# The RWKV inverse by odd rows and columns, two heads on the halves of the array

## What was changed

In the changed kernel the two heads of a pair are laid beside each other by chunk ([chunk, head, token]), and a level multiplies only the odd rows and columns:

- `lx` takes as weights only the odd columns of the triangle (64 of them), for head 0 into output partitions 0 to 63 and for head 1 into 64 to 127. For levels 4 and 5 POOL gathers those columns beforehand (two copies a pair, `k.LC`, behind `invert_blocks`); for level 6 they are the second half of the triangle.
- One DVE multiply masks both heads (level 6: a copy). The two DVE adds into the even columns stay apart, one after the other.
- For levels 5 and 6, ACT first gathers the odd columns of both heads (`x_odd`, a new instruction and a new wait); 4 transposes and one ACT copy then serve both heads. The last transposes are done by halves of the chunks, both heads together.
- `xm` multiplies 64 rows by 128 columns, the heads in turn on the row halves.
- The blocks' DRAM tensors are skewed, so that all 64 diagonal blocks have one stride: one DMA reads them, one writes the inverses, one the transposed inverses of the 32 odd blocks. The read-back takes three DMAs, the transposed one half as large into `k.diag`. All but the block DMAs now move in runs of 512 bytes. That is 7 DMAs a pair.
- SP newly waits, ahead of the read-back into the single buffer `k.diag`, for level 4's `xm` of pair j-1; POOL newly waits for `lx` of pair j-1 before it overwrites `k.LC`.
- `INVERT` falls from 14 to 11 steps. W and A lie on the two partition halves of one tile, so their two products use different row halves.

```
     def invert(j):
+        for lv in range(SEED, LEVELS):
+            if lv > SEED:
+                pe.wait_ge(*s.inv.at((j, lv - 1)))
...
+            if lv < LEVELS - 1:
+                pe.wait_ge(*s.l_odd.at((j, lv)))
+            out = take(k, ("lx", j, lv), s.mx, (j, lv))
+            for t in range(NB):
+                for u in range(2):
+                    left = k.LC[lv][:, t, u, :] if lv < LEVELS - 1 else LT[:, t, u, HD:P]
+                    mm = pe.matmul(out[HD * u:HD * u + HD, t * HD:t * HD + HD], left, even(IX[:, t, u, :], lv), start=True, stop=True)
+            yield
+            if lv > SEED:
+                pe.wait_ge(*s.x_odd.at((j, lv)))
+                for t in range(NB):
+                    mm = pe.transpose(out[:, t * P:t * P + P], k.XO[:, t, :, :].rearrange("p u t -> p (u t)"), c("ident"))
+            yield
+            outs = [take(k, ("xm", j, lv, u), s.inv, (j, lv, u)) for u in range(2)]
+            pe.wait_ge(*s.mx.at((j, lv)))
+            if lv > SEED:
+                pe.wait_ge(*s.xt.at((j, lv)))
+            for t in range(NB):
+                for u in range(2):
+                    hs = slice(HD * u, HD * u + HD)
+                    mm = pe.matmul(outs[u][:, t * HD:t * HD + HD], k.XC[lv > SEED][hs, t, :], k.MX[hs, t, :], start=True, stop=True)
+            yield
...
+        pe.matmul(w[:, :], k.W2[0:HD, js], k.TWA[0:HD, :], start=True, stop=True)
+        pe.matmul(a[:, :], k.W2[HD:P, js], k.TWA[HD:P, :], start=True, stop=True).then_inc(*s.lora.tick(j))
...
+                act.wait_ge(*s.inv.at((j, lv - 1)))
+                act.activation(put_odd(k.XO[:, :, :, :], lv), odd(k.IX[j % 2], lv), ACT.Copy).then_inc(*s.x_odd.tick((j, lv)))
...
         invert_blocks(k, j)
+        for lv in range(SEED, LEVELS - 1):
+            if j:
+                pool.wait_ge(*s.lx.at((j - 1, lv)))
+            pool.tensor_copy(put_odd(k.LC[lv], lv), odd(k.LT[j % 2], lv)).then_inc(*s.l_odd.tick((j, lv)))
...
+        sp.dma_start(matrices("triangles"), triangles(k.LT[j % 2])).then_inc(*s.l_out.tick(j))
...
+        sp.dma_start(square(k.LB), blocks("triangles", 0)).then_inc(*s.l_blocks.tick(j))
...
+        sp.dma_start(blocks("inverses", 0), square(k.XB)).then_inc(*s.x_blocks.tick())
+        sp.dma_start(blocks("odd_inverses_t", BASE), square(k.ZB[1:HD:2, :])).then_inc(*s.x_blocks.tick(j))
...
+        sp.dma_start(triangles(k.IX[j % 2]), matrices("inverses")).then_inc(*s.x_start.tick())
+        if j:
+            sp.wait_ge(*s.xm.at((j - 1, SEED)))
+        for u in range(2):
+            rows = matrices("odd_inverses_t").rearrange("r (c u) t -> u r c t", u=2)[u]
+            sp.dma_start(k.XC[0][HD * u:HD * u + HD, :, :], rows).then_inc(*s.x_start.tick(*([j] if u else [])))
```

More of the change, by code:

```diff
@@ L1566, in rwkv_sync @@
             *k.s.low_loaded.tick(*(["all"] if n == 2 else [])))
-    for n, name in enumerate(("inverses", "inverses_t")):
-        k.sp.dma_start(k.io[name], k.io["zeros"]).then_inc(*k.s.zeroed.tick(*(["all"] if n else [])))
+    for n, (name, rows, step) in enumerate((("inverses", HD, 1), ("odd_inverses_t", HD // 2, 2))):
+        k.sp.dma_start(k.io[name], k.io["zeros"][0:rows, 0:BASE * P + step * BASE]).then_inc(*k.s.zeroed.tick(*(["all"] if n else [])))
     k.sp.wait_ge(*k.s.x.at((mlp_stage, KT - 1)))
@@ L1579, in low_wa_tensor @@
             pe.wait_ge(*s.mixed.at((c, j)))
-            pe.matmul(out[0:HD, :], k.WA[:, j, at:at + HD], mixed(k, (c, j))[:, :], start=(j == 0),
+            pe.matmul(out[at:at + HD, :], k.WA[:, j, at:at + HD], mixed(k, (c, j))[:, :], start=(j == 0),
                       stop=(j == KT - 1)).then_inc(*s.low.tick((c, j)))
@@ L1729, in rwkv_scalar @@
             was, low = low, low + 4 * low_steps(g, k0)
-            for c, end, out, fn in ((W_, 8, k.TW, ACT.Tanh), (A_, 16, k.TA, ACT.Copy)):
+            for c, end, rows, fn in ((W_, 8, slice(0, HD), ACT.Tanh), (A_, 16, slice(HD, P), ACT.Copy)):
                 if was < end <= low:
                     act.wait_ge(*s.low.at((c, KT - 1)))
-                    act.activation(out[:, :], k.bank["low", c][0:HD, :], fn).then_inc(*s.low_act.tick(c))
+                    act.activation(k.TWA[rows, :], k.bank["low", c][rows, :], fn).then_inc(*s.low_act.tick(c))
             if (g, k0) == (1, 0):
@@ L1955, in states @@
+        for half in range(2):
+            out = take(k, ("xt", j, LEVELS, half), s.xt, (j, LEVELS, half))
+            pe.wait_ge(*s.inv.at((j, LEVELS - 1)))
+            for t in range(2):
+                for u in range(2):
+                    mm = pe.transpose(out[:, (2 * t + u) * P:(2 * t + u) * P + P], IX[:, 2 * half + t, u, :], c("ident"))
+            mm.then_inc(*s.x_turned.tick((j, LEVELS, half)))
+            yield
     def states(j):
@@ L2313, in core_sync, with matrices, blocks @@
     sp, s = k.sp, k.s
[L2314 to L2321 removed]
+    def matrices(name):
+        flat = k.io[name].rearrange("(n b) x -> n (b x)", n=2 * NB)
+        rows = flat.shape[1] // P - 1
+        return flat[:, 0:rows * P].rearrange("n (r t) -> r n t", t=P)
+    def blocks(name, first):
+        return k.io[name][:, first:first + BASE * P].rearrange("q (r t) -> q r t", t=P)[:, :, 0:BASE]
+    square = lambda ap: ap.rearrange("q (r t) -> q r t", t=BASE)
+    triangles = lambda ap: ap.rearrange("p c u t -> p (c u) t")
     sp.wait_ge(*s.zeroed.at("all"))
@@ L2329, in core_sync @@
             sp.wait_ge(*s.based.at(j - 1))
-        for b in range(P // BASE):
-            sp.dma_start(blocks(k.LB, b), diagonal("triangles", b)).then_inc(*s.l_blocks.tick(*([j] if b == P // BASE - 1 else [])))
+        sp.dma_start(square(k.LB), blocks("triangles", 0)).then_inc(*s.l_blocks.tick(j))
         sp.wait_ge(*s.based.at(j))
@@ L3041, in program @@
     io["x_kept"] = nc.dram_tensor("x_kept", [P, KT, T], F32).ap()
-    for name in ("triangles", "inverses", "inverses_t"):
-        io[name] = nc.dram_tensor(name, [P, 2 * T], F32).ap()
+    for name, blocks, step in (("triangles", HD, 1), ("inverses", HD, 1), ("odd_inverses_t", HD // 2, 2)):
+        io[name] = nc.dram_tensor(name, [blocks, BASE * P + step * BASE], F32).ap()
     io["out"] = nc.dram_tensor("out", _OUT, F32, kind="ExternalOutput").ap()
```

156 lines of the change are left out of this document (66 added, 90 removed).

## The program it belongs to

```
def step(state, inp):
    r_t, w_t, k_t, v_t, kk_t, b_t = inp
    sa = jnp.einsum('bhvk,bhk->bhv', state, -kk_t)
    state = (state * w_t[:, :, None, :] + sa[..., None] * b_t[:, :, None, :]
             + v_t[..., None] * k_t[:, :, None, :])
    y = jnp.einsum('bhvk,bhk->bhv', state, r_t)
    return state, y
```

## Baseline

| what | value |
|---|---|
| median of 3 runs | 2740.37 us (2735.52 to 2743.35) |
| the profiled execution, its own time | 2742.55 us |
| its span, first to last instruction | 2741.2 us |
| mean granted TensorE clock | 0.946 |
| PE busy over the span | 2534.0 us, 92% |
| POOL / DVE / ACT busy | 1047.7 / 1026.9 / 843.8 us |
| first product of the inverse of pair 0 (L1935) | at 903.93 us |
| RWKV core, from the first decay product to the output's first product | about 849 to 1218 us |

### One profiled run, no edit

The page is one execution under the profiler, slowest core; times in us unless marked ns, Lnnn a source line. Parts: engine busy times, 40 slices in busy tenths (PEclk is TensorE's granted clock), DMA queues, the critical chain, the costliest instruction groups (busy, mean ns, idle before and its releaser), DMA issues.

```text
span 2741.2 us, 30181 instructions
## 1 busy us (share of the span) xinstructions
PE 2534.0 (92%) x12066; PEld 1992.0 (73%) x12066; DVE 1026.9 (37%) x1688; ACT 843.8 (31%) x1239; POOL 1047.7 (38%) x576
## 2 busy tenths in 40 slices
PE   8989999998997799989999998999969977899997
PEld 5656788886564788847888877888848756688885
DVE  3673420316624465435312233212253553421224
ACT  3354431422232132333422332212232262322221
POOL 5576344442233221213444433444444413344441
PEclk9999999999997699989999999999979988899998
DMA  4211223224111211121233222223222202123320
GB/s 146 62 32 32 93 93 106 92 94 152 62 56 36 53 53 53 44 77 62 92 101 99 92 92 77 93 95 105 77 68 89 81 16 67 57 93 101 99 88 35
DMA packets 154579, 213.45 MB, mean 78 GB/s; under 512 B 35637, under 2 KB 82186, under 8 KB 154154
## 3 DMA queue, kind: packets, MB, share of 16 engines
q1 hardware_dynamic: 153184, 208.53, 23.9%
q10 hardware_dynamic: 1258, 3.01, 0.4%
HBM read 202.08 MB, written 10.49 MB: 78 GB/s over the span
## 4 chain that ended last, share of the span: by engine, by line
PE 80%; DVE 10%; ACT 3%; issue 3%; POOL 2%; DMA 1%; SPq 0%; ACTq 0%; DVEq 0%; POOLq 0%
PE bank L519 22%; PE bank L520 22%; PE bank L521 22%; PE bank L1935 2%; PE bank L1951 2%; DVE h_lo L616 1%; PE bank L1899 1%; DVE score L913 1%; POOL prob L1035 1%; DVE top L910 1%; PE bank L1940 1%; DVE ssq L648 1%; ACT scratch L633 1%; DVE scratch L1505 1%; PE bank L689 1%
## 5 line engine op out<-in xcount | busy, mean ns | idle before, releaser
L502 POOL TENSOR_TENSOR w_lo<-raw,w_hi 128x2048 fp32r<-128x2048 f32 (+2 forms) x174 | 789.8, 4540 | 1283.9 <-ACT w_hi L471 1283.9
L519 PE MATMUL bank<-h_hi,w_lo 128*128 128x512 f32 x1832 | 737.9, 403 | 50.2 <-DVE h_lo L616 32.9
L520 PE MATMUL bank<-h_lo,w_hi 128*128 128x512 f32 x1832 | 723.4, 395 | 0.0
L521 PE MATMUL bank<-h_hi,w_hi 128*128 128x512 f32 x1832 | 723.1, 395 | 0.0
L471 ACT ACTIVATE w_hi<-raw 128x2048 fp32r<-128x2048 f32 (+2 forms) x174 | 327.1, 1881 | 794.1 <-PE bank L521 794.1
L519 PEld LDWEIGHTS bank<-h_hi,w_lo 128*128 128x128 f32 x1832 | 350.1, 191 | 159.2 <-issue 39.9
L520 PEld LDWEIGHTS bank<-h_lo,w_hi 128*128 128x128 f32 x1832 | 350.7, 191 | 74.5 <-issue 4.2
L521 PEld LDWEIGHTS bank<-h_hi,w_hi 128*128 128x128 f32 x1832 | 350.0, 191 | 74.9
L519 PE MATMUL bank<-u_hi,w_lo 128*128 128x512 f32 x512 | 199.2, 389 | 0.0
L520 PE MATMUL bank<-u_lo,w_hi 128*128 128x512 f32 x512 | 199.2, 389 | 0.0
L521 PE MATMUL bank<-u_hi,w_hi 128*128 128x512 f32 x512 | 199.2, 389 | 0.0
(11 more groups left out here) (384 smaller groups left out, 3143.9 us busy)
## 6 DMA issues: line engine op xcount, KB each, us to landing
raw<-in_w_ffn_in SPq DMA_DIRECT2D x88, 512.0 KB, 4.6
raw<-in_mlp_w_up SPq DMA_DIRECT2D x32, 1024.0 KB, 5.3
raw<-in_mlp_w_down SPq DMA_DIRECT2D x32, 1024.0 KB, 5.1
raw<-in_w_ffn_out SPq DMA_DIRECT2D x20, 1024.0 KB, 5.0
raw<-in_rwkv_w_rkv SPq DMA_DIRECT2D x12, 1024.0 KB, 5.1
raw<-in_w_mix_in SPq DMA_DIRECT2D x12, 1024.0 KB, 5.1
raw<-in_dsa_w_in SPq DMA_DIRECT2D x8, 1024.0 KB, 5.3
raw<-in_dsa_w_o SPq DMA_DIRECT2D x8, 512.0 KB, 5.7
```

The source lines that it names most:

```text
L502: pool.tensor_tensor(k.Wl[w][:, 0:n], raw[:, 0:n], k.Wh[w][:, 0:n], ALU.subtract).then_inc(*s.w_lo.tick(i))
L519: pe.matmul(out, wl, xh, start=first, stop=False)
L520: pe.matmul(out, wh, xl, start=False, stop=False)
L521: return pe.matmul(out, wh, xh, start=False, stop=last)
```

## Measured

The kernel now needs 1.7% less time.

The changed kernel takes **2691.19 us** (median of 4 runs, 2687.45 to 2691.99) where the kernel before takes 2737.94 on the same chip: a ratio of **0.9829**, 95% interval 0.9811 to 0.9847. The profiled execution took 2690.41 us (span 2689.1), 52.1 less than before's 2742.55.

A forecast was written before the change was run, and what follows sets the result against it. PE's own list bounds the full stages, with the blocks' way through DRAM second; start -6, stage 0 -9, stages 1 to 5 -27.5, stages 6 and 7 -9, clock +7 give -44.5: 2696 us against the median, range 2671 to 2730.

The forecast's parts named there:

- What bounds the kernel: RWKV core stages: PE's own list is the bound at 35.4 us a stage; blocks' way through DRAM, 31.8 us, second.
- `lx`: PE's product with 64 weight columns, heads in turn on column halves: 1.08 us for 16 instructions, bounds 0.55 and 1.88.
- Rival 3: In `lx`, column halves do not run side by side: 1.88 us for both heads, 2713 us in all; chance 0.09.
- W and A: Two products on different row halves, partly side by side on PE: 0.4 us saved in stages 0 to 5, bounds 0 and 0.95.
- Saved on PE: PE's list per pair: 14.0 us of products and transposes become 8.3, saving 5.7, plus 0.4 from W and A.
- the rule I left out: On PE, changing tiling mode drains TensorE: 0.08 us a change, some 12 new changes, 1.0 us a stage, whole 2703.
- New waits: PE waiting at level 5's masked product and between level 5's `xm` and level 6's `lx`: 0.6 us a stage, bounds 0 and 4.
- The chain: Blocks' way through DRAM, mask to landed read-back: from 31.8 to 26 to 27 us, bounds 24.5 and 31, allowing a 29.9 us stage.
- Stage 0: Pair 0's stage at 1.2 GHz: products and transposes fall from 24.3 to 15.1 us, saving 9 us.
- Stages 6 and 7: Last two stages, without `head`: 5.1 us saved each, but pair 7's chain holds stage 6 near 27 us: -9 us.
- The clock: PE's granted clock: one 6.9 us loss in the old time, more short waits may bring another: +7 us, bounds -7 and +14.
- Rival 4: PE drops to 1.2 GHz after short waits, losing 6.9 us a time; 2778 us at two a stage; chance 0.08.

The follow-up runs named there:

- Experiment 3: Changed kernel with the three block DMAs issued in 8 parts each again (8 in, 16 out): ratio 1.0025 to the kernel before, 2747.0 us.
- experiment 1: Changed kernel with `lx` issuing one head's 8 instructions, then the other's, not in turn: ratio 0.9842 to the kernel before, 2696.6 us.
- Experiment 4: Changed kernel with only ACT's order altered (x_odd, `mid` and the large exponentials moved later): ratio 0.9846 to the kernel before, 2696.82 us.
- experiment 2: Changed kernel with `xm` issuing one head's 8 instructions, then the other's, not in turn: ratio 0.9926 to the kernel before, 2720.34 us.
- experiment 8: Changed kernel with ACT's altered order, pair 1's early triangles and extra constant products before stage 0: ratio 0.9846 to the kernel before, 2693.89 us.
- experiment 11: Experiment 2 with extra constant products filling PE's short waits: ratio 0.9862 to the kernel before, 2701.32 us.

## Afterwards

### Why the prediction was right

The forecast of 2696 us (2671 to 2730) held: 2691.19, by the forecast case and not by a rival. Step by step:

- **What bounds the kernel**: right. PE's list bounds the full stages and the chain through DRAM is the limit behind it. Experiment 3 shows the second limit: with a chain of 36.5 us PE waits for the read-back.
- **`xm`** 1.09 taken, 0.94 to 1.04 measured. **`lx`** 1.08 taken, 0.61 to 0.69 measured: mis-sized. I took the row with 128 moving columns; 64 moving columns on a column half cost 38 ns, close to the lower bound. Rival 3 had no case: even not in turn a group takes 0.89 us and not 1.88 (experiment 1). The Trainium skill, "TensorE: Matmul & The Clock Gate", section The mechanism, has weight loads overlap running matmuls only when the row group differs. Here the turn between column halves alone takes 0.28 of the 0.89 us; what overlaps in it, loads or products, is not shown.
- **W and A**: 0.4 taken, 0.85 measured, nearly the upper bound of 0.95: both run side by side throughout (966.05 and 966.06).
- **Saved on PE**: 6.1 forecast, 7.7 measured on these groups, of which the unchanged neighbours gave back 1.1. The Trainium skill, "TensorEngine Tiling (Array Packing)", section Key Properties, says that a change of tiling mode drains TensorE; this is the rule I left out, at an estimated 1.0 us. About half of the 1.1 stands right ahead of new waits, so at most the other half can be a price of the changes of form.
- **New waits**: mis-sized. 0.6 us taken, 2.0 measured (2.6 now, 0.6 before), within the bounds of 0 to 4. Both places that I found are there, 0.78 us at level 5's `xm` behind DVE's scan and 0.26 ahead of level 6's `lx`. What I missed is ACT's queue: the copies of `sa` stand behind work that is not urgent, for 1.5 us a stage. Experiment 4 removes nearly half of the 2.6 by ACT's order alone. So a stage is 30.75 us for 29.9, and stages 1 to 5 gained 23.4 without the clock (30.3 - 6.9), for 27.5.
- **The chain**: 26 to 27 forecast, 27.8 measured. The triangles land in 3.2 us as taken, but POOL, from its first copy at 963.72 to the write at 977.24, takes 13.5 us for 12.5. It allowed the stage, with 3 us to spare.
- **Before pair 0**: -6 forecast, -4.8 measured; that is what pair 0's own chain shrank by. **Stage 0**: -9 forecast, -7.1 measured. Of its 27.11 us PE is idle in 5.4 between the steps of the inverse, for which I had no term. **Stages 6 and 7**: -9 forecast, -10.1 measured; stage 6 took 26.1 us, bound by PE and not by pair 7's chain (none of PE's waits in it is for a DMA), so there the path was wrong.
- **The clock**: +7 forecast, and the largest error of the sum, 13.9 us: the one old loss stayed out, and no new one came, worth -6.9. The other terms came out 6 us too hopeful together, so the sum was within 7.6 us of this execution. Rival 4 had the right mechanism and a price of 6.9 us within the 1.4 to 8.7 of experiments 1, 2, 4 and 8. That it passed the changed kernel by is luck, not earned by anything in the argument: in the profiles of experiments 1, 4 and 8 small edits brought one fall, in experiment 2 four.

### What to carry to other kernels

When products of half height or width are put side by side, size them by instructions of the same number of moving columns, and charge the shorter list for its handovers: a wait that was hidden by the other half's work appears on the engine's queue that feeds it, in the order in which that queue was written. Where a list of small products loses the clock to short waits, constant products in those waits can be worth more than they cost; look at the clock of every stage before believing a stage's length.

### What the runs showed of the hardware

- In the full stages of experiments 1, 2, 4 and 8 the granted clock fell to 0.50 with no PE wait longer than 1.1 us near it, each time 16 to 19 us into the stage, just behind its short waits. A fall cost 1.4 to 8.7 us, and filling the waits removed all four of experiment 2 (experiment 11). Which stage it takes is not explained: in its profile the changed kernel waits 2.6 us in every full stage and has none, experiment 4 waits 1.45 and has one. The Trainium skill, "TensorE: Matmul & The Clock Gate", section A second HAM failure mode: psum-queue depth-cycling, tells of a kernel whose clock oscillates because TensorE idles for moments between groups of matmuls; experiments 2 and 11 agree.
- Float32 products of 64 rows by 128 weight columns with 64 moving columns take 94 ns one after another and 63 ns in turn on the two row halves; of 128 rows by 64 weight columns, 56 and 38 ns on the two column halves. Two products with 512 moving columns on the two row halves take little more than one alone (1.06 us for both, 0.95 for each before).
